# Reordering the key and query sums, the first output splits and the mask product of an attention layer

## The edit

Three things change in the attention layer. The squares of the keys get a buffer of their own (`ksq`), and VectorE sums and scales the first half of the keys ahead of the queries' non-rotary sums and factors; ScalarE's roots follow that order. The splits of the first three pieces of `mla_out` leave the rounds m = 2 and 3 and are put into steps 5, 6 and 7 of the attention, on ScalarE after the exponentials of the step, on VectorE after the scaling of the probabilities. The mask is one product over the last 128 columns of each score bank, between the two others, with a copy of the identity and of the mask in float32r, which GpSimd makes beforehand. EARLY is 3, MH is 8, NB is 2.

```diff
--- before.py
+++ after.py
@@ -140,6 +140,9 @@
     hnorm = place("hnorm", [P, 50])
     xres = place("xres", [P, NB, D])
     hT_at = top[0]
+    ident_s = place("ident_s", [P, P], F32R, at=hT_at + KD * SEQ * 4 + D * 4)
+    late_r = place("late_r", [P, P], F32R, at=hT_at + KD * SEQ * 4 + D * 4 + P * 4)
+    ksq = place("ksq", [P, NB, MH, NOPE], at=hT_at + 2 * KD * SEQ * 4)
     hT = place("hT", [P, KD, SEQ])
     hTh = place("hTh", [P, KD, SEQ], F32R)
     hTl = place("hTl", [P, KD, SEQ], F32R)
@@ -395,7 +398,7 @@
     cos_ready, qr_ready = sem("cos_ready"), sem("qr_ready")
     natural_full, natural_ready = sem("natural_full"), sem("natural_ready")
     sqrt_in, sqrt_ready, trig_in, trig_ready = sem("sqrt_in"), sem("sqrt_ready"), sem("trig_in"), sem("trig_ready")
-    sq_ready, gap_ready = sem("sq_ready"), sem("gap_ready")
+    sq_ready, gap_ready, late_made = sem("sq_ready"), sem("gap_ready"), sem("late_made")
     s_full, s_ready, p_exp, p_ready, o_full = (sem(s) for s in ("s_full", "s_ready", "p_exp", "p_ready", "o_full"))
 
     c_landed = sem("c_landed")
@@ -855,6 +858,7 @@
                                 for j in range(2) for b in range(NB)])
         pe.wait_ge(*n.next(act_read))
         pe.wait_ge(*n.next(dve_read, 2))
+        pe.wait_ge(late_made, 1)
         wait_fill(n.done[id(t_full)])
         probs_fill = {}
         for step in range(-1, MH + 2):
@@ -865,9 +869,9 @@
                 for b in range(NB):
                     o = bank[h % 2][:, b * P:b * P + (b + 1) * P]
                     pe.matmul(o, qnT[:, h, b * P:(b + 1) * P], knT[:, h, 0:(b + 1) * P], start=True, stop=False)
-                    pe.matmul(o, qrT[:, h // 2, b * P:(b + 1) * P], krT[:, h % 2, 0:(b + 1) * P], start=False,
-                              stop=False)
-                    last = pe.matmul(o, ident, const("attn_mask", b * P, (2 * b + 1) * P), start=False, stop=True)
+                    pe.matmul(o[:, b * P:(b + 1) * P], ident_s[:, :], late_r[:, :], start=False, stop=False)
+                    last = pe.matmul(o, qrT[:, h // 2, b * P:(b + 1) * P], krT[:, h % 2, 0:(b + 1) * P], start=False,
+                                     stop=True)
                 last.then_inc(*n.made(s_full))
             if 1 <= step <= MH:
                 pe.wait_ge(*n.next(p_ready))
@@ -1233,7 +1237,7 @@
         for m in range(4):
             name, width = ("mla_uq", 768) if m < 2 else ("mla_ukv", D)
             q = first[name] + m % 2 * 2 + 1
-            act_split(act, at, q + AHEAD)
+            act_split(act, at, min(q + AHEAD, first["mla_out"] - 1))
             act.wait_ge(weights_used, q + 1)
             dst = (q_nat if m < 2 else kv_nat)[:, 0].rearrange("p h d -> p (h d)")
             for i in range(2):
@@ -1249,16 +1253,17 @@
             if m == 2:
                 for i in range(MH // 2):
                     evacuate(qnT[:, 2 * i:2 * i + 2, :], col(misc["q_nope"]))
-                act.wait_ge(*n.next(sqrt_in))
-                act.activation(hnorm[:, 0:32], hnorm[:, 0:32], ACT.Sqrt).then_inc(*n.made(sqrt_ready))
             if m == 3:
                 evacuate(krT[:, :, :])
             if m >= 2:
                 half = slice(MH // 2 * (m - 2), MH // 2 * (m - 1))
                 act.wait_ge(*copied)
                 act.wait_ge(*n.next(dve_read))
-                act.activation(sq[:, :, half, 0:NOPE], kv_nat[:, :, half, 0:NOPE], ACT.Square).then_inc(
+                act.activation(ksq[:, :, half, :], kv_nat[:, :, half, 0:NOPE], ACT.Square).then_inc(
                     *n.made(sq_ready))
+                if m == 3:
+                    act.wait_ge(*n.next(sqrt_in))
+                    act.activation(hnorm[:, 0:32], hnorm[:, 0:32], ACT.Sqrt).then_inc(*n.made(sqrt_ready))
                 act.wait_ge(*n.next(sqrt_in))
                 act.activation(k_norm[:, :, half], k_norm[:, :, half], ACT.Sqrt).then_inc(*n.made(sqrt_ready))
         skip_fills(2)
@@ -1284,6 +1289,8 @@
                                          scale=hnorm[:, b * MH + h:b * MH + h + 1],
                                          accum_out=sstat[:, h % 2, 4 + b:5 + b])
                 ins.then_inc(*n.made(p_exp))
+            if MH - EARLY <= step < MH:
+                act_split(act, at, first["mla_out"] + step - (MH - EARLY))
         skip_fills(MH)
         sqrt_table()
         act_split(act, at, first["mla_out"] + MH - 1)
@@ -1687,7 +1694,7 @@
         def k_sums(part):
             half = slice(MH // 2 * part, MH // 2 * (part + 1))
             dve.wait_ge(*n.next(sq_ready))
-            step(dve.tensor_reduce(k_norm[:, :, half], sq[:, :, half, 0:NOPE], AX.X, ALU.add))
+            step(dve.tensor_reduce(k_norm[:, :, half], ksq[:, :, half, :], AX.X, ALU.add))
             dve.tensor_scalar(k_norm[:, :, half], k_norm[:, :, half], 1.0 / NOPE, EPS, ALU.mult, ALU.add).then_inc(
                 *n.made(sqrt_in))
 
@@ -1711,14 +1718,7 @@
         for m in range(4):
             name, width = ("mla_uq", 768) if m < 2 else ("mla_ukv", D)
             q = first[name] + m % 2 * 2 + 1
-            dve_split(dve, at, q + AHEAD)
-            if m == 2:
-                dve.wait_ge(*n.next(sq_ready))
-                dve.tensor_reduce(hnorm[:, 0:16], by_head(sq, 0, NOPE), AX.X, ALU.add)
-                step(dve.tensor_reduce(hnorm[:, 16:32], by_head(sq, NOPE, QK), AX.X, ALU.add))
-                dve.tensor_scalar(hnorm[:, 0:16], hnorm[:, 0:16], 1.0 / NOPE, EPS, ALU.mult, ALU.add)
-                dve.tensor_scalar(hnorm[:, 16:32], hnorm[:, 16:32], 1.0 / ROPE, EPS, ALU.mult, ALU.add).then_inc(
-                    *n.made(sqrt_in))
+            dve_split(dve, at, min(q + AHEAD, first["mla_out"] - 1))
             dve.wait_ge(weights_used, q + 1)
             dst = (q_nat if m < 2 else kv_nat)[:, 1].rearrange("p h d -> p (h d)")
             for i in range(2):
@@ -1726,13 +1726,18 @@
                 ins = dve.tensor_copy(dst[:, m % 2 * width + a:m % 2 * width + b_], latent_banks(m, 1)[i][:, 0:b_ - a])
             ins.then_inc(*n.made(dve_read))
             if m == 2:
-                q_factors()
+                dve.wait_ge(*n.next(sq_ready))
+                dve.tensor_reduce(hnorm[:, 16:32], by_head(sq, NOPE, QK), AX.X, ALU.add)
                 k_sums(0)
-        k_scale(0)
+                k_scale(0)
+        step(dve.tensor_reduce(hnorm[:, 0:16], by_head(sq, 0, NOPE), AX.X, ALU.add))
+        dve.tensor_scalar(hnorm[:, 0:16], hnorm[:, 0:16], 1.0 / NOPE, EPS, ALU.mult, ALU.add)
+        dve.tensor_scalar(hnorm[:, 16:32], hnorm[:, 16:32], 1.0 / ROPE, EPS, ALU.mult, ALU.add).then_inc(*n.made(sqrt_in))
+        k_sums(1)
+        q_factors()
         dve.wait_ge(rope_ready, 2)
         qr_flat = qr[:, :, :, :].rearrange("p b h d -> p (b h) d")
         dve.tensor_tensor(qr_flat, qr_flat, spread(hnorm[:, 16:32], ROPE), ALU.mult).then_inc(*n.made(qr_ready))
-        k_sums(1)
         k_transposed(0)
         k_scale(1)
         k_transposed(1)
@@ -1754,6 +1759,8 @@
                 dve.tensor_scalar(sc[:, 0:P], sc[:, 0:P], st[:, 6:7], None, ALU.mult)
                 dve.tensor_scalar(sc[:, P:3 * P], sc[:, P:3 * P], st[:, 7:8], None, ALU.mult).then_inc(
                     *n.made(p_ready))
+            if MH - EARLY <= stepno < MH:
+                dve_split(dve, at, first["mla_out"] + stepno - (MH - EARLY))
             if stepno == MH + 2:
                 dve_split(dve, at, first["mla_out"] + EARLY + 2)
             if stepno >= 3:
@@ -1955,6 +1962,8 @@
 
             H2 = ROPE // 2
             pool.wait_ge(*n.next(factors_ready))
+            pool.tensor_copy(ident_s[:, :], ident)
+            pool.tensor_copy(late_r[:, :], const("attn_mask", 0, P)).then_inc(late_made, 1)
             pool.memset(kz[:, :, :, :], 0.0).then_inc(*n.made(pool_step))
             pool.tensor_tensor(kpe[:, :, :], kpe[:, :, :], hnorm[:, 48:50].unsqueeze(2).to_broadcast([P, NB, ROPE]),
                                ALU.mult).then_inc(*n.made(pool_step))
```

## What the kernel has to compute

```python
def mla_mixer(h, positions, ...):          # 8 heads, nope 128, rope 64, v 128, ranks 256
    cq, ckv, k_pe = split(h @ w_in)
    q  = (rms_norm(cq, q_norm_g) @ w_uq).reshape(b, s, H, 192)
    kv = (rms_norm(ckv, kv_norm_g) @ w_ukv).reshape(b, s, H, 256)
    k_nope, v = split(kv, [128]);  q_nope, q_pe = split(q, [128])
    q_nope = rms_norm(q_nope, q_nope_g);  k_nope = rms_norm(k_nope, k_nope_g)
    q_pe = rotary(rms_norm(q_pe, q_rope_g));  k_pe = rotary(rms_norm(k_pe, k_rope_g))
    sc = (q_nope @ k_nope.T + q_pe @ k_pe.T) * 192 ** -0.5       # per head, query blocks of 128
    p = softmax(where(key // 64 <= query // 64, sc, -inf))
    return (p @ v).reshape(b, s, 1024) @ w_out
```

## Where the time went without the edit

| what | value |
|---|---|
| median of 3 runs | 1620.85 us (1618.16 to 1629.47) |
| profiled execution: time, span | 1628.98 us, 1627.2 us |
| busy, of the span | PE 94%, PE weight loads 79%, VectorE 83%, ScalarE 65%, GpSimd 5% |
| first scores of the attention | 562.51 us after the start |
| first product of the output projection | 593.13 us |
| TensorE busy, granted clock, 540 to 550 us | 6.58 of 10 us, 0.99 |
| the same, 550 to 560 us | 4.31 of 10 us, 0.50 |
| the same, 560 to 570 us | 7.88 of 10 us, 0.65 |
| the same, 570 to 580 us | 9.87 of 10 us, 1.00 |
| the same, 580 to 590 us | 8.63 of 10 us, 1.00 |
| the same, 590 to 600 us | 9.36 of 10 us, 0.83 |
| the chain, 616.24 us on, output projection done | residual sum, norm, router, experts |

### Profiler output for the unedited kernel

How to read it: one execution, slowest core, us unless ns; L and a number is a source line. 1 busy time by engine, 2 the same in 40 slices (tenths; PEclk the granted TensorE clock), 3 DMA queues, 4 the chain that set the end, 5 groups by cost and what they waited for, 6 DMA issues and landing times.

```text
span 1627.2 us, 21626 instructions
## 1 busy us (share of the span) xinstructions
PE 1527.5 (94%) x7490; PEld 1279.4 (79%) x7490; DVE 1355.0 (83%) x1493; ACT 1059.5 (65%) x1292; POOL 81.3 (5%) x83
## 2 busy tenths in 40 slices
PE   3999889999998797999999999999999999999995
PEld 3897778788887586888788788778888888888884
DVE  4799679967776655898899899899998998988996
ACT  1574554544434443887887878778888778778874
POOL 0003360000001201000000000000000000000000
PEclk9899989999998797999999999999999999999998
DMA  8558918978663205999999999999999999999995
GB/s 308 183 185 305 350 39 311 380 265 315 252 254 104 78 8 208 377 367 360 393 369 364 383 366 382 379 361 368 386 367 382 385 360 382 383 362 386 382 369 228
DMA packets 152902, 503.76 MB, mean 310 GB/s; under 512 B 9339, under 2 KB 23953, under 8 KB 146705
## 3 DMA queue, kind: packets, MB, share of 16 engines
q1 hardware_dynamic: 147056, 497.57, 82.0%
q0 software_dynamic: 1152, 4.19, 0.7%
q10 hardware_dynamic: 4640, 1.30, 0.3%
HBM read 487.31 MB, written 15.73 MB: 309 GB/s over the span
## 4 chain that ended last, share of the span: by engine, by line
issue 61%; PE 25%; DVE 7%; POOL 2%; ACT 1%; DMA 0%; POOLq 0%; DVEq 0%; ACTq 0%
PE bank L626 16%; PE bank L699 3%; DVE wlo L471 1%; DVE acc L485 1%; PE bank L594 1%; PE bank L605 1%; POOL zs L1938 1%; DVE conv L1511 1%; PE bank L544 1%; PE bank L749 0%; DVE hT L1418 0%; PE bank L912 0%; DMA rows_back<-slot_rows,slot_of_pick 0%; POOL xdt L1932 0%; PE bank L867 0%
## 5 line engine op out<-in xcount | busy, mean ns | idle before, releaser
L508 DVE TENSOR_TENSOR wlo<-double,whi 128x1024 fp32r<-128x1024 f32 x451 | 531.6, 1222 | 50.6 <-ACT whi L499 42.0
L499 ACT ACTIVATE whi<-double 128x1024 fp32r<-128x1024 f32 x451 | 462.2, 1058 | 108.3 <-PE bank L626 50.5
L626 PE MATMUL bank<-whi,xeTh 128*128 128x512 f32 x896 | 294.5, 398 | 7.6 <-DVE wlo L508 7.5
L508 DVE TENSOR_TENSOR wlo<-more_raw,whi 128x1024 fp32r<-128x1024 f32 x224 | 266.0, 1222 | 30.8 <-ACT whi L499 25.0
L626 PE MATMUL bank<-wlo,xeTh 128*128 128x512 f32 x896 | 287.9, 391 | 0.0
L626 PE MATMUL bank<-whi,xeTl 128*128 128x512 f32 x896 | 287.7, 391 | 0.0
L499 ACT ACTIVATE whi<-more_raw 128x1024 fp32r<-128x1024 f32 x224 | 232.6, 1060 | 51.6 <-PE bank L626 28.3
L626 PEld LDWEIGHTS bank<-whi,xeTh 128*128 128x128 f32 x896 | 165.1, 189 | 46.2 <-DVE wlo L508 15.2
L626 PEld LDWEIGHTS bank<-whi,xeTl 128*128 128x128 f32 x896 | 168.6, 188 | 36.2
L626 PEld LDWEIGHTS bank<-wlo,xeTh 128*128 128x128 f32 x896 | 168.8, 188 | 35.4
L459 ACT ACTIVATE whi<-raw 128x1024 fp32r<-128x1024 f32 (+1 forms) x82 | 84.7, 1047 | 88.0 <-PE bank L626 61.5
(11 more groups left out here) (362 smaller groups left out, 2055.2 us busy)
## 6 DMA issues: line engine op xcount, KB each, us to landing
double<-in_moe_w_in_dram SPq DMA_DIRECT2D x81, 2048.0 KB, 10.2
more_raw<-in_moe_w_in_dram SPq DMA_DIRECT2D x32, 2048.0 KB, 9.8
double<-in_moe_w_out_dram SPq DMA_DIRECT2D x32, 2048.0 KB, 9.8
more_raw<-in_moe_w_out_dram SPq DMA_DIRECT2D x24, 2048.0 KB, 10.2
raw<-in_ada_w_dram SPq DMA_DIRECT2D x29, 1024.0 KB, 7.0
raw<-in_ssd_w_in_dram SPq DMA_DIRECT2D x13, 1024.0 KB, 6.4
raw_ffn<-in_ada_w_dram SPq DMA_DIRECT2D x13, 1024.0 KB, 6.9
raw_ffn<-in_ffn_w_in_dram SPq DMA_DIRECT2D x12, 1024.0 KB, 7.9
```

Of the source, the lines that this page charges most:

```text
L499: act.activation(whi[:, p % SPLIT_SLOTS, :], moe_raw(j), ACT.Copy).then_inc(hi_ready, 1)
L508: dve.tensor_tensor(wlo[:, p % SPLIT_SLOTS, :], moe_raw(j), whi[:, p % SPLIT_SLOTS, :].bitcast(F32), ALU.subtract).then_inc(lo_ready, 1)
L626: last = pe.matmul(view, xx, ww[:, kk * width + c0:kk * width + c1], start=(k == 0 and i == 0), stop=(k == ktot - 1 and i == 2))
```

## Measured

Run time stayed within half a per cent, up by 0.36%.

The changed kernel took 1629.67 us (median of 20 runs, 1619.88 to 1636.01) against 1622.49 us for the kernel before (20 runs, 1618.07 to 1629.47): a ratio of 1.0036, 95% interval 1.0019 to 1.0052, or about 5.8 us more (3.1 to 8.4). It lies inside the predicted range, at its upper end, and is within 1%.

The account below looks back on a forecast made before the run. VectorE bounds the stretch ahead of the attention, TensorE and VectorE are nearly level inside, TensorE paces behind. Terms -3.8 - 2.3 + 6.8 give some +0.7 us, perhaps a microsecond more for the clock; predicted 1621.5 us, range 1614 to 1630.

Parts of the forecast that it names:

- Three pieces leave VectorE, and the first scores come 3.5 to 4 us earlier: Ahead of the attention: three output pieces leaving VectorE are worth at least 3.5 us; first scores 3.5 to 4 us earlier.
- the new waits roughly replace the old ones: Ahead of the attention: the reordered sums are the same work, their new waits about equal to the old.
- The mask saves some 0.4 us a step: Attention steps: mask falls from 0.22 + 0.43 us a head to 0.1 to 0.2; 2 to 2.5 us saved with first heads.
- The steps with a split last about 5.1 us: Three attention steps: VectorE waits for ScalarE's copy after the exponentials; 5.1 us instead of 2.97, costing 6.5 to 7 us.
- TensorE, less busy, may keep the lower clock longer: Start of the output projection: TensorE, less busy in the split steps, may stay at the lower clock, about a microsecond more.
- The prediction's strongest way to slower: Attention's second half and output projection's start: half clock stretches each step further, about 8 us in all, 1629 us.
- The sum: Whole change: -3.8 - 2.3 + 6.8, some +0.7 us, with perhaps a microsecond more for TensorE's clock.

## Afterwards

### Why the prediction was nearly right in its sum, and what it left out

The main cause: the three output pieces, whose splits moved from ahead of the attention into three of its steps, cost more there than their absence ahead and the shorter mask gave. Two of those steps grew from 2.97 us to 4.92, the third from 2.58, in all 6.3 us, and in each VectorE waited 1.51 us for ScalarE's copy. With the splits put back, and the rest of the change kept, the kernel took 0.9957 of the time before (0.9940 to 0.9974), where the changed kernel took 1.0036 (1.0019 to 1.0052), and 1.0009 (0.9987 to 1.0031) when it was repeated. Between the last emptying of the queries and the end of the output projection the traces have 84.4 us before, 86.5 and 86.3 changed, 79.4 with the splits put back.

The moved splits are not the whole cause. Moved alone, with the sums and the mask as before, they left the kernel at 0.9998 of the time before (0.9978 to 1.0017). From the last emptying of the queries to the first scores the four combinations took, in us:

| order of the sums | splits ahead | splits moved |
|---|---|---|
| old | 30.68 | 25.52 |
| new | 29.97 | 27.39 |

So the new order gives 0.7 us while the splits stand ahead and costs 1.9 us once they are gone. TensorE's clock has no part in it: its projections there ran at 2.4 GHz and its last eight transposes took 1.98 us in all four traces. Within the attention the long steps cost 6.3 us with the old mask and 7.0 with the new, since the shorter mask shortens the other steps but not these. Another 2 us, at the first heads, came from an earlier return to 2.4 GHz in the one trace with the splits moved alone; whether the move brings that about is open.

1. **Three pieces leave VectorE, and the first scores come 3.5 to 4 us earlier.** Right in kind, somewhat too large: 3.29 us. The step that missed is that the new waits roughly replace the old ones: with the splits moved and the old order of the sums kept, the gain was 5.16 us, so three pieces were worth more than the forecast and the new order took 1.87 us back. With one split gone, VectorE arrives before ScalarE has squared the keys and waits 1.57 us for them, and then 0.28 us for the root. Between the two a small operation on eight numbers a partition, which takes 0.17 us elsewhere, takes 1.25. The timeline of VectorE in the changed kernel:

```profile
544.81 1.22 DVE L1697 TENSOR_REDUCE hnorm<-ksq 128x8 f32<-128x1024 f32 x1 [1.57 <-ACT ksq L1262]
546.07 1.25 DVE L1698 TENSOR_SCALAR hnorm<-hnorm 128x8 f32<-128x8 f32 x1
...
553.88 0.17 DVE L1698 TENSOR_SCALAR hnorm<-hnorm 128x8 f32<-128x8 f32 x1
```

and that of GpSimd:

```profile
546.00 1.29 POOL L1988 TENSOR_TENSOR qr<-qr,q_nat 128x512 f32<-128x512 f32 x1
```

   It starts 0.07 us after GpSimd's last rotation product and ends with it, at 547.3 us; nearly eight microseconds later, with GpSimd at rest, the same line takes 0.17. It recurred in all five traces of kernels that had this order without the splits ahead (1.14 to 1.27 us), and with the splits put back, where VectorE came to it just as a product of GpSimd was ending, it took 0.17. The old order has such a hold-up as well once the splits are moved: a tensor_tensor on sixteen numbers a partition took 1.17 us instead of 0.18 and ended with the same product of GpSimd. It therefore does not explain the 1.9 us between the two orders; the two waits, 1.85 us, do. The Trainium skill, page "SBUF — State Buffer", section "Who interferes with whom", states that VectorE's tensor_scalar can take the pair of ports that it shares with GpSimd, and that the one that comes second is blocked for the whole of the other's instruction. The trace agrees. That the ports are the cause here is the page's reading; what is shown is the coincidence.

2. **The mask saves some 0.4 us a step, 2 to 2.5 us over the steps without a split.** Right: the mask fell from 0.65 to 0.12 us a head, 0.43 net, since the product behind it takes 0.05 us more each time. The steps fell from 2.97 to 2.58: TensorE still fills the chain but for some 0.05 us, in which its transposes wait for VectorE's probabilities. The first heads, at half clock, gave 1.28 us and two short steps 0.38 each, 2.04 in all, at the lower edge of the estimate.

3. **The steps with a split last about 5.1 us, and three cost 6.5 to 7 us, because VectorE waits for a copy that stands behind the exponentials.** Right in kind and slightly too large: 4.93, 4.91 and 4.92 us, 6.3 in all. With the subtraction alone put one step later, so that VectorE found the copy done, the attention took 28.3 us instead of 34.8 with the same work in it (26.9 with no split in it), and the kernel 0.9978 of the time before (0.9959 to 0.9997). That the wait and not the work was the larger part is thereby shown.

4. **TensorE, less busy, may keep the lower clock longer as the output projection begins, a microsecond more or so.** Right, for that stretch: 1.15 us in one trace, 0.96 in the other. TensorE was busy for 4.55 of the 10 us from 580 on, where it had been busy for 8.63 before, and the granted clock fell from 2.4 to 1.2 GHz between 586 and 587 us, until about 600. With idle products in the long steps it stayed at 2.4 GHz, and the output projection took 22.6 us instead of 24.3. Against the steady 2.4 GHz the cost is thus 1.7 us in the projection and 2.7 in all; the kernel before, at 1.2 GHz from about 591 to 595 us, paid part of it too. The prediction's strongest way to slower, half clock that stretches each long step and makes 1629 us, did not happen: the three steps took 4.93, 4.91 and 4.92 us, the last of them at 1.2 GHz throughout. That the time came out at 1629.67 is chance as far as that path goes.

5. **The sum.** Predicted +0.7 us and about one for the clock; the touched stretches give +2.06 and +1.86 in two traces. The terms of the first trace are -3.29, -2.04, +6.25 and +1.15 us against -3.8, -2.3, +6.8 and "a microsecond more or so". The first measurement says +5.8 us (3.1 to 8.4), the repeat +1.5 (-2.1 to +5.0). The predicted time, 1621.5 us, stands 0.65 above the median of the three runs known then and leaves out the clock's microsecond. It was 8.2 us too low; that the measured time still lay in the range, 0.3 us from its end, is owed to the width of the range. The prediction had no term for the rest of the kernel, and there the first trace has +3.94 us: 2.75 ahead of the change, 3.49 between the output projection and the experts, -2.30 in the experts. The 3.49 are TensorE's clock, half for some 24 us where it was half for 13 before: the 32 products that gather the experts' rows took 6.15 us instead of 3.81, those of the router ahead of them most of the rest. The same kernel had 28.3 us instead of 31.2 in its second trace, at half clock for some 17 us, so this is no fixed effect of the change. The page "TensorE: Matmul & The Clock Gate" of the Trainium skill, section "What's actually happening", says that how much work runs before the clock comes up differs between runs of one kernel; the two traces agree.

**What stays open.** The touched stretches put the changed kernel at 1.0012 of the time before. That lies in the interval of the repeat and just under that of the first measurement. Whether the excess of the first, about 1 us or more, is chance between runs, or a clock that comes back late more often behind the changed kernel, can't be said from one trace a measurement. The kernel before had medians of 1622.49, 1625.60 and 1627.85 us in its three measurements, so measurements of one kernel lie as far apart as the excess. The other kernels' ratios all hold the value that their stretches give. So the mechanism and its size, 2 us, rest on the traces; the 5.8 us as a whole is not explained.

### What to carry to other kernels

Work that is moved into a pipeline's steps is priced by its place in each engine's order, not by the idle time that the engines have there. A hand-over from ScalarE to VectorE within one step makes VectorE wait for all that ScalarE does first; consuming it one step later took the step from 4.9 to 3.3 us with no work less. And before moving work from a stage, look at what the engine will wait for instead. In the old order of the sums, taking the three subtractions off VectorE brought the attention 5.2 us forward (30.7 to 25.5 us); in the new order, only 2.6 (30.0 to 27.4), since VectorE then came too early to the squares. Two changes that each gain alone have to be priced together.

### What the runs showed of the hardware

- A VectorE tensor_scalar on 128x8 float32, 0.17 us when alone, took 1.14 to 1.27 us in five traces in which it began just after the start of a GpSimd product of 1.29 us, and ended with it. A tensor_tensor on 128x16, 0.18 us otherwise, took 1.17 us in the same way, and one on 128x1024 that began 0.47 us into such a product took 1.90 us instead of 1.23.
- A mask product of 128 columns in float32r takes 0.06 us in the chain at 2.4 GHz, where the float32 product of 128 columns took 0.22 in two instructions. The product behind it took 0.05 us more.
- A stretch with the same instructions, from the residual to the experts, took 27.7 to 31.6 us in seven traces without idle products right ahead of it, by where TensorE's clock came back from 1.2 to 2.4 GHz. The 31.6 us are those of the kernel with the late subtraction, whose profiled run took 1627.58 us where its median is 1620.09. A difference of a few microseconds between two traces of this kernel says nothing until the granted clock of each stretch has been compared.
